# Expert choice in a diffusion trunk kernel: the threshold search on transposed affinities, with one counting compare and one min-max pick a step

## The chip, the cores and the metric

The kernel runs on one core of a Trainium2 chip. The metric is the device time of one execution in microseconds (us). Engines are named as in the profile: PE is TensorE, PEld its weight load, DVE VectorE, ACT ScalarE, POOL GpSimd, SP SyncE, which here only issues DMAs.

## What is computed

One layer of a latent-token trunk: 2,048 tokens and 256 context tokens of width 1,024, windowed attention with 16 heads, then a mixture of 16 experts. Each expert takes its top 256 tokens by affinity, runs a SwiGLU network of width 2,048 on them, and its result, weighted by the affinity, is added back. The part that matters here is the choice of the tokens:

```python
def expert_choice_ffn(t, router, w1, w3, w2):
    bsz, n, dm = t.shape
    cap = max(1, EC_CAPACITY_FACTOR * n // N_EXPERTS)            # 256
    aff = jax.nn.softmax((t @ router).astype(jnp.float32), axis=-1)
    gate, idx = lax.top_k(jnp.swapaxes(aff, 1, 2), cap)
    xg = jax.vmap(lambda tb, ib: tb[ib])(t, idx)
    hid = jax.nn.silu(jnp.einsum("becd,edf->becf", xg, w1)) * jnp.einsum("becd,edf->becf", xg, w3)
    y = jnp.einsum("becf,efd->becd", hid, w2) * gate[..., None].astype(t.dtype)
    return jax.vmap(lambda yb, ib: jnp.zeros((n, dm), yb.dtype).at[ib.reshape(-1)].add(
        yb.reshape(-1, dm)))(y, idx)
```

All inputs are float32 and independent random numbers.

## The kernel before, in words

The program is a row of blocks, one after the other: `modulation`, `projection`, `attention`, `choice`, `experts`, `final_norm`. Between two blocks all engines meet at a barrier, so that nothing of a block starts before every engine has left the one before it. Inside a block each engine has its own list of instructions, written by hand, and the lists are tied by semaphores. The loops named `Fori` are loops on the chip.

`attention` leaves the affinities in `aff`, a tile of 128 partitions (token within a tile of tokens) by 16 tiles of tokens by 16 experts. It also leaves them beside the tokens in memory (`tok_scr`).

`choice` (L1123) turns them into a slot number for each token and expert. It first finds for each expert the bit pattern of its 256th largest affinity: positive floats order as their bits do, so 30 bits are tried from the highest down. One step (`try_bit`, L1186 to L1201) has this chain:

- DVE makes the candidate, `cand = best | bit` (L1189), compares all 256 affinities of a partition with it (`reach`, L1192), and sums the ones over the 16 tiles for each expert (`count`, L1195). Halving the bit (L1196) is beside the chain.
- PE sums over the partitions with a matrix of ones, into `ps_n` (L1240).
- DVE keeps the candidate where the sum is at least 256 (`kept`, L1198) and takes the maximum with `best` (L1201).

The first step is written out, the other 29 are a loop on the chip (`peeled`). Then `above` and `equal` (L1204, L1205) mark the tokens over and at the threshold, PE ranks them in two passes of 16 matmuls (L1231), and DVE makes `slot_of` (L1220, L1223).

`choice` also begins the stream of expert weights (`ExpertWeights`). SP loads three raw pieces of 2 MB (`load`, L1104), each of which gives two sub-pieces u. A sub-piece is split in two: ACT rounds it to `w_hi` (L1115), and the rest goes to `w_lo` (L1118). In `choice` that is ACT's and POOL's work for u = 0, 1, 2; in `experts` DVE makes each `w_lo`. A raw buffer is filled again once the two `w_lo` of its piece are made.

`experts` (L1251) starts with what is done once. SP loads a row of gates `row_g2` (L1331), POOL makes two tables of integers (L1341, L1342), and DVE turns them to 16 bits (L1419, L1420): `slots` holds 0 to 255, `token` the token numbers. Then for the first expert: DVE makes `one_hot` in one compare of 4,096 elements (`make_hot`, L1397), PE multiplies it with `token` in 32 matmuls of one column (`find`, L1468), DVE copies the token numbers out (`take_index`, L1406), POOL gathers the 256 tokens with two indirect DMAs (L1350), PE transposes them (L1478, four fills of four transposes), ACT and DVE split them into `xt_hi` and `xt_lo` (L1323, L1326), and PE begins the first expert's matmuls (L1529), 24 for each sub-piece, once all four fills are split. For each later expert the same work is spread over the expert before it, between the sub-pieces, by tables of u (`INDEX`, `TURN_X` and so on).

Of the kernel before, what the change touches and what calls it, by code (L numbers as in the profile page):

```python
# [29 lines left out]
P = 128  # L30
BANK = 512
# [1091 lines left out]
def choice(nc, d, const, stream, aff, slot_of):  # L1123
# [5 lines left out]
    NE = d.NT * d.E  # L1129
    with ExitStack() as ctx:  # L1130
# [5 lines left out]
        bit = sb("bit", [P, 1], I32)  # L1136
        best = sb("best", [P, d.E])
        cand = sb("cand", [P, d.E])
        kept = sb("kept", [P, d.E])
        reach = sb("reach", [P, d.NT, d.E], BF16)  # L1140
# [6 lines left out]
        ps_n = psum("ps_n", [P, BANK])  # L1147
        ps_r = psum("ps_r", [P, BANK])
        made, started = sem("made4"), sem("started")
        tried, compared, counted, summed, judged, raised, halved = (sem("tried"), sem("compared"), sem("counted"),  # L1150
                                                                    sem("summed4"), sem("judged"), sem("raised"), sem("halved"))
        masks_done, count_done, above_summed, missing_done = sem("masks_done"), sem("count_done"), sem("above_summed"), sem("missing_done")
        ranked, early_done, chosen_done, placed, slots_mid, slots_done = (sem("ranked"), sem("early_done"), sem("chosen_done"),
                                                                          sem("placed"), sem("slots_mid"), sem("slots_done"))
        block = ctx.enter_context(nc.Block())
# [4 lines left out]
        @block.sync  # L1160
        def _(sp):
            for n in range(stream.RAW):
                stream.load(sp, 0, n)

        @block.scalar
        def _(act):
            for u in range(stream.RING):
                stream.convert(act, 0, u, "hi")

        @block.gpsimd  # L1170
        def _(pool):
            pool.memset(ones[:], 1.0).then_inc(made, 1)
            pool.memset(upto[:], 1.0).then_inc(made, 1)
            pool.wait_ge(made, 2)
            pool.affine_select(out=upto[:], in_=upto[:], compare_op=ALU.is_ge, fill=0.0, base=0,
                               pattern=[[1, P]], channel_multiplier=-1).then_inc(made, 1)
            for u in range(stream.RING):
                stream.convert(pool, 0, u, "lo")

        @block.vector  # L1180
        def _(dve):
            dve.memset(bit[:], 1 << (NB - 1)).then_inc(started, 1)
            dve.memset(best[:], 0.0).then_inc(started, 1)
            dve.wait_ge(started, 2)

            def try_bit(i):  # L1186
                wait(dve, raised, i)
                wait(dve, halved, i)
                dve.tensor_tensor(cand[:].bitcast(I32), best[:].bitcast(I32), bit[:].broadcast_to([P, d.E]),  # L1189
                                  ALU.bitwise_or).then_inc(tried, 1)  # L1190
                dve.wait_ge(tried, i + 1)
                dve.tensor_tensor(reach[:], aff[:], over_tiles(cand[:]), ALU.is_ge).then_inc(compared, 1)  # L1192
                dve.wait_ge(compared, i + 1)
                with nc.allow_low_precision(reason="counts up to 16 are exact"):
                    dve.tensor_reduce(count[:], reach[:].rearrange("p t e -> p e t"), AX_X, ALU.add).then_inc(counted, 1)  # L1195
                dve.tensor_scalar(bit[:], bit[:], 1, None, ALU.logical_shift_right).then_inc(halved, 1)  # L1196
                dve.wait_ge(summed, i + 1)
                dve.scalar_tensor_tensor(out=kept[:], in0=ps_n[:, 0:d.E], scalar=float(d.CAP), in1=cand[:],  # L1198
                                         op0=ALU.is_ge, op1=ALU.mult).then_inc(judged, 1)
                dve.wait_ge(judged, i + 1)  # L1200
                dve.tensor_tensor(best[:], best[:], kept[:], ALU.max).then_inc(raised, 1)  # L1201
            peeled(dve, NB, try_bit)
            dve.wait_ge(raised, NB)
# [6 lines left out]
            dve.tensor_scalar(missing[:], ps_n[:, 0:d.E], -1.0, float(d.CAP), ALU.mult, ALU.add).then_inc(missing_done, 1)  # L1210
# [42 lines left out]
def experts(nc, d, io, scratch, const, stream, slot_of):  # L1253
# [10 lines left out]
    with ExitStack() as ctx:  # L1264
# [129 lines left out]
        def _(dve):  # L1394
# [30 lines left out]
            for f in FILLS_X:  # L1425
                split_fill(dve, -1, f, "lo")
# [299 lines left out]
```

## Time and profile before

| what | before |
|---|---|
| time, median of 3 runs | 3795.37 us (3794.72 to 3795.73) |
| span of the profiled execution, first to last instruction | 3793.6 us |
| what lies around the span, by the median | 1.8 us |
| PE busy | 3459.8 us, 91% of the span |
| DVE busy | 2080.8 us, 55% |
| ACT busy | 1497.5 us, 39% |
| POOL busy | 793.9 us, 21% |
| choice, from the barrier before it to `slot_of` | 1338.1 to 1423.2 us |
| from there to the first matmul of the first expert | 1423.2 to 1446.3 us |

The profiled execution has no time of its own beside its span; it is set beside the median. A share of busy time is a mean over the stages of the program. Two stages have to be read apart here: the choice, in which PE is nearly idle, and the experts, in which it is busy from end to end.

### The profile page before, as it was taken

How to read it: one execution, taken by the hardware profiler on the slowest of the kernel's cores; microseconds unless marked ns; L12 is line 12 of the kernel's file. 1: busy time of each engine (PE TensorE's matmuls, PEld its weight loads, DVE VectorE, ACT ScalarE, POOL GpSimd, SP SyncE). 2: the span in 40 equal slices, each digit the busy share in tenths (PEclk: the TensorE clock that was granted, in tenths of full speed). 3: DMA queues.
4: the chain of work that ended last, by engine and by line, in shares of the span. 5: the costliest groups of instructions: out<-in, count | busy, mean ns of one | idle time of the engine just before them, and what ended most of it. 6: DMA issues, size and time to landing. Idle time of an engine off the chain costs nothing. (4 is left out here: it accounts for less than half of the span.)

```text
span 3793.6 us, 49261 instructions
## 1 busy us (share of the span) xinstructions
PE 3459.8 (91%) x17279; PEld 2752.9 (73%) x17279; DVE 2080.8 (55%) x2371; ACT 1497.5 (39%) x1832; POOL 793.9 (21%) x592
## 2 busy tenths in 40 slices
PE   4999789999999817999999999999999999999990
PEld 1888567777777616888888888888888888888870
DVE  2555466666666464545545555555555555545546
ACT  1222355555555303343343343344334333334331
POOL 2334126555555510000000000000000000000005
PEclk8999789999999958999999999999999999999995
DMA  7445533332332124556556556656656656656535
GB/s 244 132 151 174 175 89 93 96 100 91 105 97 91 62 78 164 195 193 203 193 188 199 192 184 200 200 181 208 197 185 201 199 177 199 199 178 206 194 101 196
DMA packets 339615, 617.34 MB, mean 163 GB/s; under 512 B 17988, under 2 KB 104036, under 8 KB 337508
## 3 DMA queue, kind: packets, MB, share of 16 engines
q1 hardware_dynamic: 313448, 569.69, 44.4%
q0 software_dynamic: 9216, 33.82, 4.0%
q10 hardware_dynamic: 16896, 13.11, 1.1%
q8 instruction: 33, 0.54, 0.1%
q14 instruction: 22, 0.18, 0.0%
HBM read 543.54 MB, written 73.04 MB: 163 GB/s over the span
## 5 line engine op out<-in xcount | busy, mean ns | idle before, releaser
L1118 DVE TENSOR_TENSOR w_lo<-raw,w_hi 128x2048 fp32r<-128x2048 f32 x381 | 873.3, 2292 | 1063.5 <-ACT w_hi L1115 1063.5
L1115 ACT ACTIVATE w_hi<-raw 128x2048 fp32r<-128x2048 f32 x384 | 735.7, 1916 | 1362.5 <-PE ps_a L1529 721.4
L1366 POOL DMA_INDIRECT res_scr<-y,index_out x32 | 73.1, 2284 | 1858.6 <-DVE y L1415 1737.7
L1529 PE MATMUL ps_b<-w_hi,xt_hi 128*128 128x512 f32 x1024 | 407.9, 398 | 0.0
L1529 PE MATMUL ps_a<-w_hi,xt_hi 128*128 128x512 f32 x1024 | 405.7, 396 | 1.4 <-DVE xt_lo L1326 1.4
L1529 PE MATMUL ps_a<-w_hi,xt_lo 128*128 128x512 f32 x1024 | 404.1, 395 | 0.0
L1529 PE MATMUL ps_b<-w_hi,xt_lo 128*128 128x512 f32 x1024 | 404.1, 395 | 0.0
L1529 PE MATMUL ps_a<-w_lo,xt_hi 128*128 128x512 f32 x1024 | 404.0, 395 | 0.0
L1529 PE MATMUL ps_b<-w_lo,xt_hi 128*128 128x512 f32 x1024 | 403.9, 394 | 0.0
L886 DVE TENSOR_TENSOR pt_lo<-ps_pt,pt_hi 128x512 fp32r<-128x512 f32 x320 | 219.2, 689 | 154.0 <-ACT pt_hi L788 152.0
L872 DVE TENSOR_REDUCE neg_max<-ps_s 128x1 f32<-128x641 f32 x256 | 209.8, 820 | 118.2 <-PE ps_s L980 118.0
L740 POOL TENSOR_SCALAR prob<-prob,inv 128x641 f32<-128x641 f32 x256 | 200.9, 805 | 345.5 <-DVE inv L879 345.5
L788 ACT ACTIVATE pt_hi<-ps_pt 128x512 fp32r<-128x512 f32 x320 | 191.0, 598 | 208.0 <-PE ps_pt L990 204.3
L780 ACT ACTIVATE prob<-ps_s,neg_max 128x641 f32<-128x641 f32 x256 | 203.2, 794 | 139.7 <-DVE neg_max L872 139.6
L1529 PEld LDWEIGHTS ps_a<-w_hi,xt_hi 128*128 128x128 f32 x1024 | 192.7, 188 | 46.5 <-DVE xt_lo L1326 1.7
L1529 PEld LDWEIGHTS ps_a<-w_hi,xt_lo 128*128 128x128 f32 x1024 | 192.7, 188 | 45.7
L1529 PEld LDWEIGHTS ps_b<-w_hi,xt_lo 128*128 128x128 f32 x1024 | 192.7, 188 | 45.3
L1529 PEld LDWEIGHTS ps_a<-w_lo,xt_hi 128*128 128x128 f32 x1024 | 192.8, 188 | 44.8
L1529 PEld LDWEIGHTS ps_b<-w_lo,xt_hi 128*128 128x128 f32 x1024 | 192.9, 188 | 43.3
L1529 PEld LDWEIGHTS ps_b<-w_hi,xt_hi 128*128 128x128 f32 x1024 | 192.8, 188 | 43.3
L1529 PE MATMUL ps_a<-w_hi,ht_hi 128*128 128x512 f32 x512 | 204.3, 399 | 0.0
L1529 PE MATMUL ps_a<-w_lo,ht_hi 128*128 128x512 f32 x512 | 203.4, 397 | 0.0
(208 smaller groups left out, 6348.7 us busy)
## 6 DMA issues: line engine op xcount, KB each, us to landing
raw<-in_moe_w SPq DMA_DIRECT2D x192, 2048.0 KB, 8.0
k_in<-kt_scr SPq DMA_DIRECT2D x64, 384.0 KB, 4.2
ada_raw<-in_ada_w SPq DMA_DIRECT2D x16, 1024.0 KB
qt_scr<-qt_out SPq DMA_DIRECT2D x16, 1024.0 KB, 4.7
q_in<-qt_scr SPq DMA_DIRECT2D x64, 256.0 KB, 3.6
v_in<-v_scr SPq DMA_DIRECT2D x64, 192.0 KB, 3.6
ada_raw<-in_ada_w SPq DMA_DIRECT2D x4, 2048.0 KB, 17.3
x_in<-in_x SPq DMA_DIRECT2D x16, 512.0 KB, 5.7
```

The costliest lines, as they stand in the source:

```text
L740: last = pool.tensor_scalar(prob[pg][:, h, :], prob[pg][:, h, :], inv[pg][:, h:h + 1], 1.0, ALU.mult, ALU.mult)
L780: act.activation(prob[g][:, h, :], ps_s[h % 2][:, W0:C1 + 1], ACT.Exp, bias=neg_max[g % 2][:, h:h + 1], accum_out=total[g][:, h:h + 1]).th ...
L788: act.activation(pt_hi[b][:], ps_t[b][:], ACT.Copy).then_inc(pt_hi_done, 1)
L872: dve.tensor_reduce(neg_max[g % 2][:, h:h + 1], ps_s[h % 2][:, W0:C1 + 1], AX_X, ALU.max, negate=True).then_inc(maxed, 1)
L886: dve.tensor_tensor(pt_lo[b][:], ps_t[b][:], pt_hi[b][:].bitcast(F32), ALU.subtract).then_inc(pt_lo_done, 1)
L1115: eng.activation(self.w_hi[b][:], src, ACT.Copy).then_inc(self.w_hi_done, 1)
L1118: eng.tensor_tensor(self.w_lo[b][:], src, self.w_hi[b][:].bitcast(F32), ALU.subtract).then_inc(self.w_lo_done, 1)
L1366: pool.indirect_dma_start(scratch["res"], bass.IndirectOffsetOnAxis(ap=index_out[s][:], axis=0), y[:, s, :], None, compute_op=ALU.add).the ...
L1529: last = pe.matmul(acc[:, s, :], x[:, k0 + k, rows], w[b][:, k, :], start=(first and k == 0 and i == 0), stop=(stop and k == KH - 1 and i ...
```

## The change

The search is made on the transposed affinities. PE transposes `aff` into `ps_at`, and DVE copies it to `aff_t`: there a partition is one expert and one of 8 groups of token tiles, and holds 256 affinities. The candidate is now one number for each partition. A step is:

- DVE compares the 256 affinities with the candidate, and the same instruction sums the ones into `found`, by its accumulator (`accum_out`).
- PE adds a constant, by a matmul of one row and one column, and the sum of `found` over the 8 partitions of the expert, by the matrix `same` (4 where two partitions belong to one expert). The result is 4 x (count - 255): at least 4 where 256 or more reach the candidate, 0 or less elsewhere. Affinities are below 4.
- DVE has meanwhile made the two next candidates, for either outcome (one `bitwise_or` of two elements). One instruction with `min` and `max` then picks the threshold and the next candidate by that result.

The two `option` tiles take turns. The 30 steps are written out in place of a loop. After them the threshold is spread over a 128x128 tile, transposed by PE and copied to `best`; from `above` on the choice is as before.

Beside that: POOL makes the tables' integers during the choice and ACT turns them to 16 bits; SP loads `row_g2` during the choice; POOL makes no `w_lo` there. In `experts` the first `one_hot` is made in 16 compares of 256 elements, and PE starts on it after every four. DVE makes `w_lo` of u = 0 and 1 behind `take_index`, ahead of the four fills of `xt_lo`, and that of u = 2 behind them. PE begins u = 0 of each expert when two of the four fills are split, and u = 1 when all are.

```diff
-def choice(nc, d, const, stream, aff, slot_of):
+def choice(nc, d, io, scratch, const, stream, aff, slot_of, tables):
...
+    LIFT = 4.0
+    PER = P // d.E
...
         def _(sp):
             for n in range(stream.RAW):
                 stream.load(sp, 0, n)
+            sp.dma_start(row_g2[:], scratch["mod"][0:1, 5 * d.D:6 * d.D].broadcast_to([P, d.D])).then_inc(row_loaded, 16)
+            sp.wait_ge(row_loaded, 16)
...
         def _(act):
             for u in range(stream.RING):
                 stream.convert(act, 0, u, "hi")
+            act.wait_ge(iotas, 2)
+            act.activation(slots[:], slots_i[:], ACT.Copy).then_inc(tables_done, 1)
+            act.activation(token[:], token_i[:], ACT.Copy).then_inc(tables_done, 1)
...
+            pool.memset(offset[:], -LIFT * (d.CAP - 1)).then_inc(made, 1)
...
-            for u in range(stream.RING):
-                stream.convert(pool, 0, u, "lo")
+            pool.iota(slots_i[:], [[1, d.CAP]], base=0, channel_multiplier=0).then_inc(iotas, 1)
+            pool.iota(token_i[:], [[P, d.NT]], base=0, channel_multiplier=1).then_inc(iotas, 1)
...
         def _(dve):
-            dve.memset(bit[:], 1 << (NB - 1)).then_inc(started, 1)
-            dve.memset(best[:], 0.0).then_inc(started, 1)
-            dve.wait_ge(started, 2)
-
-            def try_bit(i):
...
-            peeled(dve, NB, try_bit)
-            dve.wait_ge(raised, NB)
+            dve.tensor_reduce(mod_e[:], const["ident"][:].rearrange("p (a e) -> p e a", e=d.E), AX_X,
+                              ALU.add).then_inc(same_made, 1)
+            dve.wait_ge(same_made, 1)
+            dve.tensor_scalar(same[:], copies(mod_e[:], 1, PER), LIFT, None, ALU.mult).then_inc(same_made, 1)
+            dve.memset(option[0][:, 3:4], 0.0).then_inc(branched, 1)
+            dve.memset(option[0][:, 1:2].bitcast(I32), 1 << (NB - 1)).then_inc(branched, 1)
+            dve.wait_ge(aff_turned, 1)
+            dve.tensor_copy(aff_t[:], ps_a[:]).then_inc(aff_moved, 1)
+            dve.wait_ge(aff_moved, 1)
...
+            for i in range(NB):
+                opt = option[i % 2]
+                if i == 0:
+                    dve.wait_ge(branched, 2)
+                else:
+                    dve.wait_ge(judged, i)
+                dve.tensor_scalar(reach[:], aff_t[:], opt[:, 1:2], 0.0, ALU.is_ge, ALU.add,
+                                  accum_out=found[:]).then_inc(counted, 1)
+                dve.tensor_scalar(opt[:, 0:4:2].bitcast(I32), opt[:, 1:4:2].bitcast(I32),
+                                  (1 << (NB - 2 - i)) if i < NB - 1 else 0, None, ALU.bitwise_or).then_inc(branched, 1)
+                dve.wait_ge(branched, i + 3)
                 dve.wait_ge(summed, i + 1)
-                dve.scalar_tensor_tensor(out=kept[:], in0=ps_n[:, 0:d.E], scalar=float(d.CAP), in1=cand[:],
-                                         op0=ALU.is_ge, op1=ALU.mult).then_inc(judged, 1)
...
+                dve.scalar_tensor_tensor(out=option[(i + 1) % 2][:, 1:4:2], in0=opt[:, 0:2], scalar=ps_n[i % 2][:, 0:1],
+                                         in1=opt[:, 2:4], op0=ALU.min, op1=ALU.max).then_inc(judged, 1)
+            dve.wait_ge(judged, NB)
+            dve.tensor_copy(best_wide[:], option[NB % 2][:, 3:4].broadcast_to([P, P])).then_inc(widened, 1)
+            dve.wait_ge(best_turned, 1)
+            dve.tensor_copy(best[:], ps_a[:, 0:d.E]).then_inc(best_done, 1)
+            dve.wait_ge(best_done, 1)
...
         def _(pe):
+            for j in range(2):
+                last = pe.transpose(ps_a[:, j * P:(j + 1) * P],
+                                    aff[:, j * PER:(j + 1) * PER, :].rearrange("p t e -> p (t e)"), const["ident"][:])
+            last.then_inc(aff_turned, 1)
...
+            for i in range(NB):
+                wait(pe, judged, i - 1)
+                pe.matmul(ps_n[i % 2][:, 0:1], ones[0:1, :], offset[:], start=True, stop=False)
                 pe.wait_ge(counted, i + 1)
-                wait(pe, judged, i)
-                pe.matmul(ps_n[:, 0:d.E], ones[:], count[:], start=True, stop=True).then_inc(summed, 1)
-            peeled(pe, NB, count_all)
+                pe.matmul(ps_n[i % 2][:, 0:1], same[:].rearrange("p a e -> p (a e)"), found[:],
+                          start=False, stop=True).then_inc(summed, 1)
+            pe.wait_ge(widened, 1)
+            pe.wait_ge(aff_moved, 1)
+            pe.transpose(ps_a[:, 0:P], best_wide[:], const["ident"][:]).then_inc(best_turned, 1)
...
-def experts(nc, d, io, scratch, const, stream, slot_of):
+def experts(nc, d, io, scratch, const, stream, slot_of, tables):
...
-            dve.wait_ge(counted, 2)
-            dve.tensor_copy(slots[:], slots_i[:]).then_inc(tables_done, 1)
-            dve.tensor_copy(token[:], token_i[:]).then_inc(tables_done, 1)
-            dve.wait_ge(tables_done, 2)
-            dve.wait_ge(row_loaded, 16)
-            make_hot(0)
+            for t in range(d.NT):
+                dve.tensor_scalar(one_hot[:, t, :], slots[:], slot_of[:, t, 0:1], None, ALU.is_equal).then_inc(hot_first, 1)
+            dve.wait_ge(hot_first, d.NT)
+            dve.sem_inc(hot, 1)
             take_index(0)
+            for u in range(2):
+                convert(dve, 0, u, "lo")
             for f in FILLS_X:
                 split_fill(dve, -1, f, "lo")
+            for u in range(2, RING):
+                convert(dve, 0, u, "lo")
...
-            pe.wait_ge(tables_done, 2)
-            find(0)
+            for s in range(NS):
+                for t in range(d.NT):
+                    if s == 0 and t % 4 == 0:
+                        pe.wait_ge(hot_first, t + 4)
+                    last = pe.matmul(ps_i[:, s:s + 1], one_hot[:, t, s * P:(s + 1) * P], token[:, t:t + 1],
+                                     start=(t == 0), stop=(t == d.NT - 1))
+            last.then_inc(indexed, 1)
...
+                        if u < 2:
+                            pe.wait_ge(lo_done, FILLS * e + d.KD // 4 * (u + 1))
                         if u == 0:
-                            pe.wait_ge(lo_done, FILLS * e + d.KD // 2)
```

The order of instructions, at the three places that the prediction speaks of. On DVE, one turn of the search's loop before, then the change's lead-in and first written-out step:

```order
L1189 TENSOR_TENSOR cand<-best,bit 128x16 [waits halved,raised]
L1191 REGISTER_ALU
L1192 TENSOR_TENSOR reach<-aff,cand 128x256 [waits tried]
L1195 TENSOR_REDUCE count<-reach 128x16 [waits compared]
L1196 TENSOR_SCALAR bit<-bit 128x1
L1198 SCALAR_TENSOR_TENSOR kept<-ps_n,cand 128x16 [waits summed4]
L1201 TENSOR_TENSOR best<-best,kept 128x16 [waits judged]
L76 REGISTER_ALU
L76 COMPARE_AND_BRANCH
```

```order
L1202 TENSOR_SCALAR same_bf<-mod_e 128x128 [waits same_made]
L1203 MEMSET option 128x1
L1204 MEMSET option 128x1
L1206 COPY aff_t<-ps_at 128x256 [waits aff_turned]
L1217 TENSOR_SCALAR reach,found<-aff_t,option 128x256 [waits branched,aff_moved]
L1219 TENSOR_SCALAR option<-option 128x2
L1223 SCALAR_TENSOR_TENSOR option<-option,ps_n 128x2 [waits summed4,branched]
```

Six instructions of DVE a step have become three, five links of its chain two, and the register and branch instructions are gone.

On DVE again, from the start of the experts' block to the first expert's u = 0, before and in the change:

```order
L1419 CAST slots<-slots_i 128x256 [waits iotas]
L1420 CAST token<-token_i 128x16
L1397 TENSOR_TENSOR one_hot<-slots,slot_of 128x4096 [waits row_loaded,tables_done]
L1406 CAST index<-ps_i 128x1 [waits indexed]
L1406 CAST index<-ps_i 128x1
L1326 TENSOR_TENSOR xt_lo<-ps_et,xt_hi 128x512 [waits e_hi_done] x4
L1435 COPY gate<-xg 128x2 [waits gathered]
```

```order
L1445 TENSOR_SCALAR one_hot<-slots,slot_of 128x256 x16
L1431 CAST index<-ps_i 128x1 [waits hot_first,indexed]
L1431 CAST index<-ps_i 128x1
L1118 TENSOR_TENSOR w_lo<-raw,w_hi 128x2048 [waits ew_hi_done] x2
L1356 TENSOR_TENSOR xt_lo<-ps_et,xt_hi 128x512 [waits e_hi_done] x4
L1118 TENSOR_TENSOR w_lo<-raw,w_hi 128x2048 [waits ew_hi_done]
L1463 COPY gate<-xg 128x2 [waits gathered]
```

The casts and the wait for `row_g2` are gone from here, and three `w_lo` have come, two of them ahead of `xt_lo`.

On PE, the search's end in the change, where each step has two matmuls in place of one:

```order
L1271 MATMUL ps_n<-found,same_bf 128x1 [waits counted]
L1269 MATMUL ps_n<-offset_bf,ones_bf 128x1 [waits judged]
L1271 MATMUL ps_n<-found,same_bf 128x1 [waits counted]
L1275 MATMUL ps_at<-ident,best_wide 128x128 [waits aff_moved,widened]
```

The matmul of the constant stands ahead of the wait for the step's count, and waits only for the pick two steps back.

## Rows read from the trace of the kernel before

**Rows 1.** The page: busy time of each engine, with share of the span.

```profile
PE 3459.8 (91%) x17279; PEld 2752.9 (73%) x17279; DVE 2080.8 (55%) x2371; ACT 1497.5 (39%) x1832; POOL 793.9 (21%) x592
```

**Rows 2.** Stretches: length, busy us of PE, PEld, DVE, ACT, POOL, granted clock, DMA.

```profile
1368.00:1378.00 10.00, 0.93 (x5) 0.52 (x5) 7.48 (x27) 0.00 (x0) 0.00 (x0) 0.50 0.00 0
1600.00:1744.00 144.00, 143.97 (x673) 116.71 (x672) 77.40 (x50) 56.53 (x42) 7.43 (x6) 1.00 0.60 198
```

**Rows 3.** Timeline of the search: start us, us, engine, line; first `cand`, last step, two masks.

```profile
1338.28 0.17 DVE L1189 TENSOR_TENSOR cand<-best,bit 128x16 int32<-128x16 int32 x1
...
1413.98 0.17 DVE L1189 TENSOR_TENSOR cand<-best,bit 128x16 int32<-128x16 int32 x1 [0.25 <-DVE best L1201]
1414.19 0.43 DVE L1192 TENSOR_TENSOR reach<-aff,cand 128x256 bf16<-128x256 f32 x1
1414.65 0.61 DVE L1195 TENSOR_REDUCE count<-reach 128x16 bf16<-128x256 bf16 x1
1415.31 0.20 PE L1240 MATMUL ps_n<-count,ones_bf 128*128 128x16 bf16 x1 [2.01 <-DVE count L1195]
1415.55 0.17 DVE L1198 SCALAR_TENSOR_TENSOR kept<-ps_n,cand 128x16 f32<-128x16 f32 x1 [0.23 <-PE ps_n L1240]
1415.96 0.43 DVE L1204 TENSOR_TENSOR above<-aff,best 128x256 bf16<-128x256 f32 x1
1416.31 0.42 DVE L1205 TENSOR_TENSOR equal<-aff,best 128x256 bf16<-128x256 f32 x1
```

**Rows 4.** Timeline of the search where POOL makes `w_lo`.

```profile
1348.01 13.43 POOL L1118 TENSOR_TENSOR w_lo<-raw,w_hi 128x2048 fp32r<-128x2048 f32 x3 [8.95 <-ACT w_hi L1115]
...
1348.79 3.77 DVE L1201 TENSOR_TENSOR best<-best,kept 128x16 f32<-128x16 f32 x1
...
1357.06 4.67 DVE L1192 TENSOR_TENSOR reach<-aff,cand 128x256 bf16<-128x256 f32 x1
```

**Rows 5.** Groups by line: forms near those that the change brings (busy, mean ns).

```profile
L457 DVE TENSOR_SCALAR ada_sum<-ada_raw,c_act 128x256 f32<-128x256 f32 x16 | 5.5, 344 | 0.0
...
L825 ACT ACTIVATION_READ_ACCUMULATOR lg_exp<-ps_y,lg_max 128x1 f32 x16 | 3.2, 198 | 0.0
```

**Rows 6.** Timeline from `slot_of` to the first expert's first matmul.

```profile
1422.95 0.29 DVE L1223 TENSOR_SCALAR slot_of<-slot_of 128x256 f32<-128x256 f32 x1
...
1427.75 4.42 DVE L1397 TENSOR_TENSOR one_hot<-slots,slot_of 128x4096 f16<-128x4096 f16 x1 [3.35 <-DMA row_g<-mod_scr]
...
1432.32 0.99 PE L1468 MATMUL ps_i<-token,one_hot 128*128 128x1 f16 x32 [9.87 <-DVE one_hot L1397]
1433.35 0.23 DVE L1406 CAST index<-ps_i 128x1 uint32<-128x1 f32 x2 [1.18 <-PE ps_i L1468]
1434.58 1.24 POOL L1350 DMA_INDIRECT xg<-tok_scr,index  x1 [10.59 <-DVE index L1406]
1436.12 0.95 POOL L1350 DMA_INDIRECT xg<-tok_scr,index  x1 [0.30 <-issue]
...
1441.40 3.51 PE L1478 MATMUL ps_et<-ident,xg 128*128 128x128 f32 x16 [8.09 <-DMA xg<-tok_scr,index]
...
1444.03 0.69 DVE L1326 TENSOR_TENSOR xt_lo<-ps_et,xt_hi 128x512 fp32r<-128x512 f32 x1 [0.16 <-ACT xt_hi L1323]
...
1446.32 0.51 PE L1529 MATMUL ps_a<-w_hi,xt_hi 128*128 128x512 f32 x1 [1.41 <-DVE xt_lo L1326]
```

**Rows 7.** Timeline later, at an expert's start, DVE alone.

```profile
1735.20 2.29 DVE L1118 TENSOR_TENSOR w_lo<-raw,w_hi 128x2048 fp32r<-128x2048 f32 x1 [1.77 <-ACT w_hi L1115]
```

**Rows 8.** The same stretch, POOL alone.

```profile
1733.96 1.61 POOL L1366 DMA_INDIRECT res_scr<-y,index_out  x1 [115.68 <-DVE y L1415]
1735.88 3.06 POOL L1366 DMA_INDIRECT res_scr<-y,index_out  x1 [0.30 <-issue]
```

**Rows 9.** The page: queue of instruction fetches; landing of a raw piece.

```profile
q8 instruction: 33, 0.54, 0.1%
...
raw<-in_moe_w SPq DMA_DIRECT2D x192, 2048.0 KB, 8.0
```

More of the change, by code:

```diff
@@ L1135, in choice @@
         upto = sb("upto_bf", [P, P], BF16)
-        bit = sb("bit", [P, 1], I32)
+        mod_e = sb("mod_e", [P, d.E])
+        same = sb("same_bf", [P, PER, d.E], BF16)
+        offset = sb("offset_bf", [1, 1], BF16)
+        aff_t = sb("aff_t", [P, NE])
+        reach = sb("reach", [P, NE], BF16)
+        found = sb("found", [P, 1], BF16)
+        option = [sb(f"option{b}", [P, 4]) for b in range(2)]
+        best_wide = sb("best_wide", [P, P])
         best = sb("best", [P, d.E])
-        cand = sb("cand", [P, d.E])
-        kept = sb("kept", [P, d.E])
-        reach = sb("reach", [P, d.NT, d.E], BF16)
         count = sb("count", [P, d.E], BF16)
@@ L1184, in _ @@
-            dve.wait_ge(started, 2)
-            def try_bit(i):
[L1187 to L1196, printed above, removed]
-                dve.wait_ge(summed, i + 1)
-                dve.scalar_tensor_tensor(out=kept[:], in0=ps_n[:, 0:d.E], scalar=float(d.CAP), in1=cand[:],
-                                         op0=ALU.is_ge, op1=ALU.mult).then_inc(judged, 1)
-                dve.wait_ge(judged, i + 1)
-                dve.tensor_tensor(best[:], best[:], kept[:], ALU.max).then_inc(raised, 1)
@@ L1209, in _ @@
             dve.wait_ge(above_summed, 1)
[L1210 removed]
+            dve.tensor_scalar(missing[:], ps_n[0][:, 0:d.E], -1.0, float(d.CAP), ALU.mult, ALU.add).then_inc(missing_done, 1)
             dve.wait_ge(missing_done, 1)
@@ L1245, in _ @@
             pe.wait_ge(judged, NB)
-            pe.matmul(ps_n[:, 0:d.E], ones[:], count[:], start=True, stop=True).then_inc(above_summed, 1)
+            pe.matmul(ps_n[0][:, 0:d.E], ones[:], count[:], start=True, stop=True).then_inc(above_summed, 1)
             pe.wait_ge(chosen_done, 1)
             rank(chosen).then_inc(placed, 1)
-def experts(nc, d, io, scratch, const, stream, slot_of):
+def experts(nc, d, io, scratch, const, stream, slot_of, tables):
     KH, RING, FC, HF, SUBS = stream.KH, stream.RING, stream.FC, stream.HF, stream.SUBS
@@ L1513, in body @@
                             wait(pe, y_done, 2 * NS * e)
-                        elif first:
+                        elif first and u > 2:
                             c = u // 4
```

35 lines of the change are left out of this document (18 added, 17 removed).

## The prediction

> **What bounds the kernel now.** I read the page first. PE is busy for 91% of the span [rows 1], but that is a mean over stages, so the stretches come next [rows 2]. In the experts PE works 143.97 of 144 us at full clock (1.00, the 2.4 GHz level). In the search it works 0.93 of 10 us, at 0.50, the 1.2 GHz level, and DVE 7.48. Two things follow. What the choice and the start of the first expert give up comes off the end one for one, because everything behind them is a row of experts bound by PE. And the changed wait at u = 0 and u = 1 of the *later* experts is worth nothing: there is no idle time for it to remove.
>
> The timeline of the search tells where its time goes [rows 3]. From the first `cand` at 1338.28 to `above` at 1415.96 are 77.68 us for 30 steps. The last step shows the chain: `cand` at 1413.98, `reach` 0.21 later, `count` 0.46 later, PE's matmul 0.66 later, `kept` 0.24 later, then 0.41 for `kept` and `best` together, and in the loop 0.25 more before the next `cand`. Not all steps are alike: while POOL makes `w_lo`, 13.43 us for three, DVE's small instructions take 3.77 and 4.67 us where a `reach` takes 0.43, with one like them between [rows 4]. From the start of `best` at 1348.79 to the end of `reach` at 1361.73 are 12.94 us, for work that takes 0.17 + 0.25 + 0.64 in a clean step: 11.9 us lost. The other 65.8 us make 2.19 a step.
>
> Behind the search the path runs through `slot_of`, `one_hot`, `find`, the gather, the transposes and the fills to the first matmul at 1446.32 [rows 6].
>
> **The step.** No row shows a DVE compare with an accumulator. Its bounds:
> - A compare of 128x256 with one number per partition takes 0.344 us at the least, the form of L457 [rows 5]. At the most the elements run at the pace of `reach`, 0.43, and L457's extra for the pointer comes on top, 0.344 - 0.29 (`slot_of`, the same size with a constant [rows 6]) = 0.05: 0.48. I take 0.48, since the sum needs every element in one chain.
> - The accumulator's result may cost nothing, or a full read like ACT's, 0.198 [rows 5]. A DVE instruction that waits for nothing starts 0.08 before the end of the one ahead (`equal`, 0.35 behind the start of `above`, which takes 0.43 [rows 3]), so a short read adds little: I take 0.06. `found` is there after 0.54 (0.34 to 0.68).
>
> The Trainium skill (SBUF — State Buffer, "Who interferes with whom") excludes the `tensor_scalar` form that writes its accumulator from the modes that use both ports; by that 0.48 would be the value, and no row here tests it.
>
> Then PE begins 0.05 later (`count` ends at 1415.26, the matmul starts 0.05 later), and DVE's pick 0.24 after that [rows 3]. The pick costs what `kept` does, 0.205 start to start, and 0.05 for its pointer: 0.26 (0.21 to 0.30). Sum: 0.54 + 0.05 + 0.24 + 0.26 = **1.09 us a step**, 0.83 by the low ends, 1.27 by the high ones. The loop's 0.25 is gone. Two things I cost at nothing: the two-element `bitwise_or` runs in the 0.29 us of PE's turn, and PE's matmul of the constant stands ahead of its wait for `found`. Without that cover each would add at most 0.2 a step.
>
> **Ahead and behind the 30 steps.** The two transposes take 3.51 / 16 = 0.22 each [rows 6] and some 0.3 until DVE sees them; the copy from PSUM takes 0.43 like `reach`. The matrix `same` is made meanwhile. Lead-in: 1.0 us more than today's memsets (0.8 to 1.5). Behind them come a spread of 128x128 (0.3), a transpose (0.3) and a copy of 16 columns (0.2): 0.8 us (0.6 to 1.2). The search takes 1.0 + 30 x 1.09 + 0.8 = 34.5 in place of 77.68: **43.2 us less**, of which 11.9 are the collision with POOL. That one goes because POOL makes no `w_lo` there.
>
> **The first `one_hot`.** Today `slot_of` ends at 1423.24 and `one_hot` at 1432.17; between them lie the barrier, the casts and a wait of 3.35 us for `row_g2` [rows 6]. All but the barrier leave the path: the integers go to POOL, idle in the search; the casts to ACT, idle behind its third `w_hi`; `row_g2` to SP behind three raw pieces of 8.0 us each [rows 9]. That is done by some 30 us into a choice that should last about 42. SP now waits for it ahead of the barrier, and were it late, every engine would wait there. With the barrier at 0.35, the 16 compares start at 1423.6. Each has L457's form; they overlap by 0.08 as `above` and `equal` do, so 0.26 each, or 4.2 us, ending at 1427.9: **4.3 us less**. Bounds: 0.19 each (3.0 us) if 16-bit elements help, 0.40 (6.4 us) at `reach`'s pace. By the Trainium skill (VectorE: DVE Perf Modes, "The perf-mode tier table") 16-bit `tensor_scalar` in SBUF runs at 4 elements a cycle, which by estimate would make it 3.1 us. `find` has 12 of its 32 matmuls behind it by then, at 0.99 / 32 each: **0.4 us less**.
>
> **The gather.** Here the change puts something in the way. DVE starts two `w_lo` right behind `take_index`, 1433.5 to 1438.0 on today's clock, and POOL issues the two gathers from 1434.58 [rows 6]. Later in the trace a `w_lo` runs from 1735.20 to 1737.49 [rows 7]. The indirect DMA that POOL starts before it takes 1.61 us, the one that starts under it takes 3.06 and ends at 1738.94, that is 1.45 after the `w_lo` [rows 8]. So POOL waits for DVE's instruction to end. Then the first gather runs from 1435.8 to 1437.05, the second starts at 1437.35, waits until 1438.0 and ends at 1438.95, against 1437.07 today: 1.9 us late, between 0 and 3.4 (both held to the end of the second `w_lo`). For the next raw piece, which now starts beside the gather, I add 0.4 (0 to 1). **2.3 us more.**
>
> **The first matmul.** It now waits for two fills. The second `xt_lo` ends at 1444.72, PE's transposes at 1444.91; the matmul came at 1446.32 [rows 6]: **1.3 us less**. The `w_lo` of u = 0 and 1 end 5 us before the first `xt_lo` wants DVE. That of u = 2 has the matmuls of u = 0 and 1 as cover: a sub-piece has 24, at no less than 144 / 673 = 0.21 us each [rows 2], so 5.1 us. POOL's and SP's queues lose what stood ahead of their first work. The fourth raw piece is issued at 1438, behind the second `w_lo`, in place of behind `row_g2`; it lands 8 us later, and its first user is sub-piece 6, whose `w_hi` can start only when the fourth sub-piece is done, at 1465 or later. PE's clock, 0.50 in the search, is 1.00 in the experts [rows 2]; the transposes ahead of the first matmul stay, so I take its rise as unmoved.
>
> **Sum.** 43.2 + 4.3 + 0.4 + 1.3 - 2.3 = 46.9. The profiled span, 3793.6, becomes 3746.7. The median lies 1.8 above that span, so I forecast **3748.5 us**.
>
> **Rivals.**
> - *The step costs its low bounds*, 0.83: two elements a cycle and a free accumulator. 7.8 us less: 3740.7. For it: L457's pace. Against: a sum is one chain. 0.13.
> - *The step costs its high bounds*, 1.27, by a full accumulator read or a constant's matmul that does not run ahead. 5.4 us more: 3753.9. For it: ACT's 0.198. 0.16.
> - *The gather is not held by `w_lo`*: 1.9 less, 3746.6. Against it stands the 3.06 of [rows 8]; for it, that the row is a scatter, not a gather. 0.15. By the Trainium skill (SBUF — State Buffer, "Who interferes with whom") a `tensor_tensor` takes only the read side of the shared pair while making descriptors needs the write side, so it would not stall them. The trace disagrees, 3.06 against 1.61.
> - *Slower: the written-out steps wait for their own code.* Place: DVE's and PE's lists in the search, which loop today. Price: a packet of the instruction queue holds 0.1% of 16 engines' 3793.6 us over 33 packets, 1.8 us [rows 9]. One awaited in every step gives 30 x 1.84 = 55 us, so 3803.7. It decides from 46.9 / 30 = 1.56 us a step on. Against it: a packet is 0.54 MB / 33, 16 KB, and a step adds five instructions. 0.02, and 0.01 for a wait near 1.56 that leaves the time where it was.
> - That the collision stays although POOL's `w_lo` are gone I count out: POOL has no other work in the search.
>
> **The numbers.** Forecast 0.53, the rest as above. The range reaches from the low step with a gather that is not held (3740.7 - 1.9) to the high step with 4 us of late gather, slow `one_hot` and lead-in on top (3753.9 + 4): 3739 to 3758. A measurement here can tell 0.2%, 7.6 us, from no change: faster 0.97, same 0.01, slower 0.02.
>
> **What would show it.** Right: compares 1.09 apart from start to start (0.48 each), no DVE instruction over 0.6 us in the search, `above` some 34.5 us after the first instruction; 16 compares in 4.2 us; the second gather ending 1.9 later behind the index than now; the first matmul before the fourth `xt_lo`; the experts as long as now. Wrong: idle DVE time put down to "issue" in the search, a step over 1.3, or a wait of PE for `w_hi` or `w_lo` in the first expert.

## The result and the profile after

| | before | change |
|---|---|---|
| median of 4 runs | 3795.55 us (3794.72 to 3798.83) | 3738.37 us (3737.85 to 3738.82) |
| ratio | | 0.9845, 95% interval 0.9834 to 0.9857 |
| span of the profiled execution | 3793.6 us | 3736.9 us |
| `choice` starts (POOL's first row in it) | 1338.06 | 1339.09 |
| from there to the last instruction on `slot_of` | 84.9 | 42.6 |
| from there to `take_index` | 10.4 | 4.6 |
| from there to the first expert's first matmul | 13.0 | 15.3 |
| from there to the last matmul of the last expert | 2245.4 | 2233.4 |
| from there to the end | 101.8 | 101.9 |

The change is 57.2 us faster, 10.1 us more than forecast and just outside the range. The table says where: the two profiled spans differ by 56.7 us, which is 42.3 in the search, 5.8 on the way to `take_index`, 2.3 lost on the way to the first matmul, and 12.0 won inside the experts, where nothing was to be won. Those four come to 57.8. The other 1.1 went the other way: the choice started 1.0 us later, behind a part of the program that is the same in both, and the way to the end took 0.1 more.

The timeline of DVE in the search, one step and the next, answers to [rows 3]:

```profile
1340.29 0.48 DVE L1217 TENSOR_SCALAR_CACHE_REDUCE reach<-aff_t,option 128x256 bf16<-128x256 f32 x1
1340.69 0.09 DVE L1217 DVE_READ_ACCUMULATOR reach<-aff_t,option 128x1 bf16 x1
1340.69 0.16 DVE L1219 TENSOR_SCALAR option<-option 128x2 int32<-128x2 int32 x1
1341.14 0.23 DVE L1223 SCALAR_TENSOR_TENSOR option<-option,ps_n 128x2 f32<-128x2 f32 x1 [0.29 <-PE ps_n L1271]
1341.40 0.48 DVE L1217 TENSOR_SCALAR_CACHE_REDUCE reach<-aff_t,option 128x256 bf16<-128x256 f32 x1
...
1364.62 0.23 DVE L1223 SCALAR_TENSOR_TENSOR option<-option,ps_n 128x2 f32<-128x2 f32 x1 [0.63 <-PE ps_n L1271]
```

A step is 1.10 to 1.12 us from compare to compare, but for one: in the 22nd the pick starts 0.36 us late, at 1364.62, and the step takes 1.46. It is the same step in the other runs of the written-out search, and the runs don't say what holds it. With it the mean of the steps is 1.11. The accumulator's read is a row of its own and ends only 0.01 behind the compare. PE's matmul starts 0.54 behind the compare's start, DVE's pick 0.31 later, the next compare 0.26 after that. No DVE instruction of the search takes over 0.48 us.

The timeline of all engines from the first `one_hot` to the first matmul answers to [rows 6]:

```profile
1382.28 3.23 DVE L1445 TENSOR_SCALAR one_hot<-slots,slot_of 128x256 f16<-128x256 f16 x16 [0.33 <-PEq L1135]
...
1386.29 0.22 DVE L1431 CAST index<-ps_i 128x1 uint32<-128x1 f32 x2 [0.79 <-PE ps_i L1523]
1386.43 4.48 DVE L1118 TENSOR_TENSOR w_lo<-raw,w_hi 128x2048 fp32r<-128x2048 f32 x2
1387.52 2.31 POOL L1375 DMA_INDIRECT xg<-tok_scr,index  x1 [47.29 <-DVE index L1431]
1390.13 1.60 POOL L1375 DMA_INDIRECT xg<-tok_scr,index  x1 [0.30 <-issue]
1390.94 0.37 SPq L1104 DMA_DIRECT2D raw<-in_moe_w  x1
...
1398.20 3.44 PE L1506 MATMUL ps_et<-ident,xg 128*128 128x128 f32 x16 [11.95 <-DMA xg<-tok_scr,index]
...
1401.58 0.50 PE L1563 MATMUL ps_a<-w_hi,xt_hi 128*128 128x512 f32 x1
```

The indirect DMAs take 2.31 and 1.60 us in place of 1.24 and 0.95, both under DVE's `w_lo`, and end 1.7 us later behind `take_index`. The transposes, which wait for the tokens, then start 6.5 us behind the end of the second, where it was 4.3, with SP's raw piece issued 0.8 us behind its start. They begin 11.91 us behind `take_index`; before it was 8.05, so they are 3.9 us late.

The experts' own pace is read best from ACT's `w_hi`: each waits for PE to be done with a sub-piece. Its timeline in the change, two rows of the first product (w1, w3), then two of the second (w2):

```profile
1489.38 1.92 ACT L1115 ACTIVATE w_hi<-raw 128x2048 fp32r<-128x2048 f32 x1 [2.67 <-PE ps_b L1563]
1494.98 1.92 ACT L1115 ACTIVATE w_hi<-raw 128x2048 fp32r<-128x2048 f32 x1 [3.69 <-PE ps_b L1563]
...
1507.10 1.92 ACT L1115 ACTIVATE w_hi<-raw 128x2048 fp32r<-128x2048 f32 x1 [3.79 <-PE ps_a L1563]
1512.54 1.91 ACT L1115 ACTIVATE w_hi<-raw 128x2048 fp32r<-128x2048 f32 x1 [3.53 <-PE ps_a L1563]
```

and two rows of the same place of the second product in the kernel before:

```profile
1551.65 1.92 ACT L1115 ACTIVATE w_hi<-raw 128x2048 fp32r<-128x2048 f32 x1 [3.74 <-PE ps_a L1529]
1557.26 1.92 ACT L1115 ACTIVATE w_hi<-raw 128x2048 fp32r<-128x2048 f32 x1 [3.69 <-PE ps_a L1529]
```

A sub-piece of 24 matmuls takes 5.44 us in w2 now, and took 5.61. In w1 and w3 it takes 5.60. The later experts' `one_hot` give the period. Their group in the change, with the starts of the first and the last:

```profile
L1422 DVE TENSOR_TENSOR one_hot<-slots,slot_of x15: 4418/4418/4421, 1411.7 to 3368.6; 128x4096 f16<-128x4096 f16 x15
```

From 1411.7 to 3368.6 are 14 experts, 139.78 us each. Before, the same rows lie 140.51 apart. So the gain is a pace: PE was never idle in either kernel, but its matmuls follow each other faster in one of the two products. From the starts of PE's weight loads, w2 takes 46.69 us an expert (median) where it took 47.68, and w1 and w3 together 93.09 where they took 92.83. The net gain of 0.74 us an expert is 11.8 over the 16, nearly all of the 12.0.

### The profile page after: what moved, and what is told of

Its sections match the earlier page's. It is cut to its first block and busy times, and to the rows that moved or that the text cites. A ratio compares the mean times of both kernels' runs of the same rounds, so it can differ in the third digit from the quotient of the medians.

```text
span 3736.9 us, 49071 instructions
## 1 busy us (share of the span) xinstructions
PE 3451.0 (92%) x17312; PEld 2752.4 (74%) x17312; DVE 2050.6 (55%) x2332; ACT 1497.7 (40%) x1834; POOL 784.0 (21%) x590
## 5 line engine op out<-in xcount | busy, mean ns | idle before, releaser
L1563 PE MATMUL ps_b<-w_hi,ht_hi 128*128 128x512 f32 x512 | 200.5, 392 | 0.0
```

Of the source, the lines that this page charges most:

```text
L1563: last = pe.matmul(acc[:, s, :], x[:, k0 + k, rows], w[b][:, k, :], start=(first and k == 0 and i == 0), stop=(stop and k == KH - 1 and i ...
```

## The theories

PE's instructions of the second product are the same in both kernels. Two things about them are not. The change sets its five tables (`slots`, `slots_i`, `token`, `token_i`, `row_g2`) aside ahead of the experts' tiles, so that `xg`, `xt`, `hid`, `ht`, `y` and `one_hot` lie 5,728 bytes (per partition, as all sizes here) higher in SBUF (theory P, the place). And PE's list has other instructions ahead of it and two other waits (theory Q, the list). In the allocation of the built programs, the start of the tiles that PE reads, in bytes modulo 256:

| tile | before | change |
|---|---|---|
| `w_hi`, `w_lo` (moving), all three of each | 224 | 224 |
| `xt_hi`, `xt_lo` (stationary in w1, w3) | 96 | 192 |
| `ht_hi`, `ht_lo` (stationary in w2) | 128 | 224 |

Each matmul reads at a multiple of 512 bytes from the start of its tiles, so the starts tell the distance for all of them. Only `ht` in the change starts where `w` does, and only it is fast. That gives P a sharper form, R: PE is fast where its two tiles start at the same place modulo 256 bytes, wherever that is, and equally slow at all other distances. The rival to it is that 224 itself is a good address.

## Experiments

The kernel before was timed again beside each group of runs. Its medians there were 3796.40, 3797.95 and 3796.59 us, against 3795.55 beside the change, and the choice started anywhere from 1337.5 to 1342.1 us in the profiled runs. So a difference of 1 to 2 us between medians of different groups shows little by itself; the small effects below rest on their stretches.

**The place alone, in the kernel before.**

```diff
         with ExitStack() as moe:
             stream = ExpertWeights(nc, d, io, moe)
+            tables = {"slots": ..., "slots_i": ..., "token": ..., "token_i": ..., "row_g2": ...}
             choice(nc, d, const, stream, aff, slot_of)
-            experts(nc, d, io, scratch, const, stream, slot_of)
+            experts(nc, d, io, scratch, const, stream, slot_of, tables)
```

The same five tiles are no longer set aside inside `experts`; those lines are left out here.

> The kernel before, with the five table tensors set aside ahead of the experts' tiles as the change does, nothing else. In the changed kernel one expert takes 139.78 us from one_hot to one_hot against 140.52, all of it in the second product (w2): 24 matmuls of a sub-piece are 0.227 apart there against 0.2335. Theory P (the place of ht_hi, ht_lo and xt in SBUF sets the pace): 139.78 us an expert, 11 to 12 us less in all, about 3784. Theory Q (PE's own list sets it: the new waits at u = 0 and 1, or where its code lies): 140.52 an expert, 3795.

Measured: 3784.20 us against 3796.40 of before in the same runs, ratio 0.9966 (0.9954 to 0.9979). Its `one_hot` rows are 139.77 us apart, and at the place of the two rows of before above, a sub-piece of w2 takes 5.44 us:

```profile
1556.09 1.92 ACT L1115 ACTIVATE w_hi<-raw 128x2048 fp32r<-128x2048 f32 x1 [3.78 <-PE ps_a L1525]
1561.53 1.91 ACT L1115 ACTIVATE w_hi<-raw 128x2048 fp32r<-128x2048 f32 x1 [3.52 <-PE ps_a L1525]
```

Theory Q falls: this kernel has the instructions of the kernel before, in the same order, and differs only in where they read and write.

**The old place modulo 2,048, in the change.**

```diff
+        pad = sb("pad", [P, 104])
         xg = sb("xg", [P, NS, d.D + d.E])
```

> The changed kernel with 416 bytes set aside ahead of xg, so that the experts' tiles lie 6144 bytes above their old places, a multiple of 2048, in place of 5728. P, with a pattern that repeats within 2048 bytes: 140.5 us an expert, 11 to 12 us more than the change, about 3750, which is then the sum of the prediction. P with a longer pattern: some third value. Q: 139.78 an expert, 3738.

Measured: 3751.56 us (3750.61 to 3752.96), 140.58 an expert. The change with the old place is 13.2 us slower (13.0 from the first expert's first matmul to the last one's last), and 3.1 us above the forecast.

```profile
L1423 DVE TENSOR_TENSOR one_hot<-slots,slot_of x15: 4417/4418/4421, 1410.8 to 3378.9; 128x4096 f16<-128x4096 f16 x15
```

**Both stationary tiles where the moving ones start.**

```diff
+        pad = sb("pad", [P, 8])
         xg = sb("xg", [P, NS, d.D + d.E])
...
+        pad2 = sb("pad2", [P, 56])
         ht_hi = sb("ht_hi", [P, HF, d.CAP], F32R)
```

> The changed kernel with 32 bytes set aside ahead of xg and 224 more ahead of ht_hi, so that xt_hi, xt_lo, ht_hi and ht_lo all start at 224 modulo 256, as w_hi and w_lo do. In the traces so far only ht of the changed kernel does that, and only there the matmuls are 0.227 apart; xt at 96 or 192 and ht at 128 give 0.2325 to 0.2335. P in this form: w1 and w3 fall to 0.227 too, 0.006 x 384 = 2.4 us an expert, 37 us in all, about 3701. P in another form: w13 moves by under 0.001, w2 may lose its gain. Q: the time of the change, 3738.

Measured: 3700.75 us (3698.31 to 3703.78), ratio 0.9746 (0.9729 to 0.9762). 256 unused bytes a partition are worth 37.6 us, nearly as much as the new search, which won 42.3. Of them 37.3 lie between the first and the last matmul of the experts. ACT's timeline in w1 and w3 shows it, 5.44 us a sub-piece where it was 5.60:

```profile
1489.88 1.92 ACT L1115 ACTIVATE w_hi<-raw 128x2048 fp32r<-128x2048 f32 x1 [2.57 <-PE ps_b L1565]
1495.32 1.92 ACT L1115 ACTIVATE w_hi<-raw 128x2048 fp32r<-128x2048 f32 x1 [3.52 <-PE ps_b L1565]
```

**Distance or address.** In this kernel `w` was moved as well, `xt` with it, and `ht` left at 224.

```diff
+        self.pad = sb("pad0", [P, 16])
         self.w_hi = [sb(f"w_hi{b}", [P, self.KH, BANK], F32R) for b in range(self.RING)]
...
+        pad = sb("pad", [P, 8])
         xg = sb("xg", [P, NS, d.D + d.E])
...
+        pad2 = sb("pad2", [P, 40])
         ht_hi = sb("ht_hi", [P, HF, d.CAP], F32R)
```

> The changed kernel with w_hi and w_lo moved up by 64 bytes (they start at 32 modulo 256), xt moved so that it starts at 32 too, and ht left at 224. Theory R (what counts is that stationary and moving operand start at the same place modulo 256): w1 and w3 at 0.227, w2 slow, at 0.2325 to 0.234. Theory A (224 itself is the good place of the stationary operand): w2 at 0.227, w1 and w3 slow.

Measured: 3704.83 us, in a single run. ACT's timeline, two rows in w1 and w3, then two in w2:

```profile
1446.81 1.92 ACT L1116 ACTIVATE w_hi<-raw 128x2048 fp32r<-128x2048 f32 x1 [3.52 <-PE ps_b L1566]
1452.25 1.92 ACT L1116 ACTIVATE w_hi<-raw 128x2048 fp32r<-128x2048 f32 x1 [3.52 <-PE ps_a L1566]
...
1504.26 1.92 ACT L1116 ACTIVATE w_hi<-raw 128x2048 fp32r<-128x2048 f32 x1 [3.77 <-PE ps_a L1566]
1509.75 1.92 ACT L1116 ACTIVATE w_hi<-raw 128x2048 fp32r<-128x2048 f32 x1 [3.57 <-PE ps_a L1566]
```

w1 and w3 run at 5.44 us a sub-piece, 0.2267 a matmul, with `xt` and `w` both at 32, so 224 is nothing special. w2, with `ht` still at 224, left 0.2267. But it went to 5.49 a sub-piece, 0.2289 a matmul, not to the 0.2325 or more that I expected of an unequal place: R holds in that equal places are fast, not in that all others are alike.

**Other distances.** Two kernels with other pads: `xt` 64 and `ht` 32 bytes behind `w` (pads of 24 and 48 floats), and 96 and 192 (32 and 16 floats).

> The changed kernel with xt 64 bytes and ht 32 bytes behind w modulo 256. Seen so far: 0 gives 0.2267, 128 gives 0.2326, 160 (ht at 128) and 224 (xt at 192) give 0.2333. If only equal places are fast: both stages at 0.232 to 0.234. If the pace repeats every 64 bytes: w1 and w3 at 0.227 (but then 128 would have been fast too, so I do not expect it). If it worsens with distance, these two lie between 0.2267 and 0.2333.

> The changed kernel with xt 96 bytes and ht 192 bytes behind w modulo 256, w at its place. In the run with w moved by 64, ht at 224 was 192 behind w and ran at 0.2289. If only the distance counts: w2 at 0.2289 here too, although both addresses differ; xt at 96, which no run has tried, at 0.2326 to 0.2333 like the other unequal ones.

Measured in a single run each: 3755.49 and 3748.04 us. All distances of the study, with the time from one weight load of PE to the next, as the mean over twelve of them and the median of these means over the trace, worked out from the starts in the traces:

| start of stationary less start of moving tile, modulo 256 | us from matmul to matmul | seen at |
|---|---|---|
| 0 | 0.2267 | `ht` in the change; `xt` and `ht` in two kernels; `xt` with `w` moved |
| 32 | 0.2333 | `ht` |
| 64 | 0.2333 | `xt` |
| 96 | 0.2343 | `xt` |
| 128 | 0.2328 (0.2317 to 0.2333, by the stretch) | `xt` before |
| 160 | 0.2333 | `ht` before |
| 192 | 0.2289 | `ht`, at two different addresses |
| 224 | 0.2333 | `xt` in the change |

The second row of 192 was foreseen from the first: what counts is the distance.

**The gather, the first of two: `w_lo` behind its issue.**

```diff
             take_index(0)
+            dve.wait_ge(index_kept, 1)
             for u in range(2):
                 convert(dve, 0, u, "lo")
```

> The changed kernel with one more wait: DVE begins the two w_lo of the first expert when POOL has issued its gathers and kept the index. After the change the tokens land 11.9 us behind the start of take_index, against 8.1 before. Theory G (DVE's w_lo holds POOL's descriptor making for 1.7 us, and the raw piece that SP issues behind the second w_lo delays the landing by 2.1): the indirect DMAs take 1.2 and 0.95 again, landing 8.1 to 8.5 behind take_index, 3.4 to 3.8 us less, 3734.8. If only POOL is held and the landing is late for another reason: 1.7 us less. If neither: the same time, or up to 1 us more for a late w_lo.

Measured: 3735.35 us (3733.88 to 3736.16), 3.0 less than the change, or 3.9 when each is taken against the kernel before beside it. The timeline of all engines:

```profile
1387.79 0.22 DVE L1431 CAST index<-ps_i 128x1 uint32<-128x1 f32 x2 [0.79 <-PE ps_i L1524]
1389.02 1.24 POOL L1375 DMA_INDIRECT xg<-tok_scr,index  x1 [47.29 <-DVE index L1431]
1390.56 0.95 POOL L1375 DMA_INDIRECT xg<-tok_scr,index  x1 [0.30 <-issue]
1391.51 0.32 POOL L1383 COPY index_out<-index 128x1 uint32<-128x1 uint32 x2
1391.87 4.50 DVE L1118 TENSOR_TENSOR w_lo<-raw,w_hi 128x2048 fp32r<-128x2048 f32 x2 [3.85 <-POOL index_out L1383]
1395.54 3.68 PE L1507 MATMUL ps_et<-ident,xg 128*128 128x128 f32 x16 [7.79 <-DMA xg<-tok_scr,index]
1396.39 0.37 SPq L1104 DMA_DIRECT2D raw<-in_moe_w  x1
```

The indirect DMAs are back at 1.24 and 0.95, the transposes 7.8 us behind `take_index`. Both `w_lo` end at 1396.37, before the first `xt_lo` at 1397.33: the same work, hidden behind the landing and not behind the issue. But this run undoes two things at once: the raw piece, which waits for the two `w_lo`, is now issued at 1396.39, behind the tokens. The first matmul comes 4.2 us sooner behind the start of the choice than in the change, and 0.3 of that is lost again up to the last one.

**The gather, the second: the raw piece alone.**

```diff
         def _(sp):
+            sp.wait_ge(gathered, 16 * NS)
             def body(e, _):
```

> The changed kernel with SP waiting for the first gather's landing before it issues the fourth raw piece; the w_lo stay ahead. It splits the 4.2 us that the gather came late: POOL's indirect DMAs stay at 2.3 and 1.6 us (1.7 late), and the landing comes back to about 4.3 us behind their end if the raw piece was what delayed it: 2.1 to 2.5 us less, 3736. If the landing stays at 6.4, the raw piece is not the cause.

Measured: POOL's rows stay at 2.30 and 1.60 us, the transposes start 4.3 us behind them, and the first matmul comes 2.2 us sooner behind the start of the choice.

```profile
1387.88 2.30 POOL L1377 DMA_INDIRECT xg<-tok_scr,index  x1 [47.28 <-DVE index L1433]
1390.49 1.60 POOL L1377 DMA_INDIRECT xg<-tok_scr,index  x1 [0.30 <-issue]
...
1396.33 0.37 SPq L1104 DMA_DIRECT2D raw<-in_moe_w  x1
1396.36 3.68 PE L1508 MATMUL ps_et<-ident,xg 128*128 128x128 f32 x16 [9.74 <-DMA xg<-tok_scr,index]
```

So the 3.9 us by which the gather came late were two things, 1.7 of POOL held by DVE and 2.2 of the raw piece in the gather's way. The time fell by only 0.7, to 3737.63. The stretch behind the first matmul shows part of the reason, in busy time by stretch; its seventh figure is PE's granted clock:

```profile
1399.70:1403.00 3.30, 3.30 (x12) 2.63 (x11) 2.99 (x3) 0.72 (x2) 0.00 (x0) 0.66 1.04 400
```

The change has 1.00 in the 3.4 us behind its first matmul, this kernel 0.66, with 12 matmuls in place of 16: the clock was not yet at its 2.4 GHz level when the matmuls began, and 1.0 us was given back (11.13 us from first matmul to the next expert's `one_hot`, against 10.13). That leaves 1.2 of the 2.2. The other 0.5 is within what the start of the choice varies by.

**POOL's `w_lo` in the search again.**

```diff
             pool.iota(token_i[:], [[P, d.NT]], base=0, channel_multiplier=1).then_inc(iotas, 1)
+            for u in range(stream.RING):
+                stream.convert(pool, 0, u, "lo")
```

and DVE's three conversions ahead of the first expert left out.

> The changed kernel with POOL making the three w_lo during the search again, and DVE none ahead of the first expert. If the collision is with whatever DVE does, the search loses what it lost before, 11.9 us, and the gather gains 4.2 (it lands 7.8 behind take_index as in the kernel before): 3738.4 + 11.9 - 4.2 = 3746. If only DVE instructions with two SBUF inputs or in a two-port mode are held: the compare with the accumulator runs on, but each step has two such instructions, so the loss is the same within 1 us. If the new small instructions slip between POOL's: under 3 us lost, 3737.

Measured: 3747.65 us, 9.3 more than the change; the choice takes 11.5 us longer up to `slot_of`, and the gather is undisturbed. DVE's timeline there:

```profile
1349.46 0.48 DVE L1219 TENSOR_SCALAR_CACHE_REDUCE reach<-aff_t,option 128x256 bf16<-128x256 f32 x1
1349.86 0.09 DVE L1219 DVE_READ_ACCUMULATOR reach<-aff_t,option 128x1 bf16 x1
1349.86 4.05 DVE L1221 TENSOR_SCALAR option<-option 128x2 int32<-128x2 int32 x1
1353.94 4.41 DVE L1225 SCALAR_TENSOR_TENSOR option<-option,ps_n 128x2 f32<-128x2 f32 x1
1358.39 0.48 DVE L1219 TENSOR_SCALAR_CACHE_REDUCE reach<-aff_t,option 128x256 bf16<-128x256 f32 x1
```

Two-element instructions take 4.05 and 4.41 us here and 0.16 and 0.23 without POOL's `w_lo`, of which one takes 4.48 (13.43 us for three). The compare of 256 elements is not held, although POOL is busy from 1349.37 to 1362.80.

**PE's start, and the split `one_hot`.** The old wait for four fills at u = 0:

```diff
-                        if u < 2:
-                            pe.wait_ge(lo_done, FILLS * e + d.KD // 4 * (u + 1))
                         if u == 0:
+                            pe.wait_ge(lo_done, FILLS * e + d.KD // 2)
```

> The changed kernel with PE's old wait: u = 0 of each expert waits for all four fills. The prediction gives the earlier start 1.3 us, at the first expert only, so 3739.7; an expert still takes 139.78 us. Theory Q's remainder (that the new waits set part of the pace) would show as 140.5 an expert. Rival: PE's clock is not up yet at the early start, so that its first matmuls run at the lower level, and less than 1.3 us is lost by starting late.

Measured: 3740.84 us, 2.5 more than the change. From the first transpose to the first matmul are 4.8 us where the change has 3.4; an expert takes 139.77. The stretch gives 1.5. The other 1.0 is not shown: the kernel before was 2.4 us slower beside this group than beside the change. And `one_hot` in one instruction:

```diff
-            for t in range(d.NT):
-                dve.tensor_scalar(one_hot[:, t, :], slots[:], slot_of[:, t, 0:1], None, ALU.is_equal).then_inc(hot_first, 1)
-            dve.wait_ge(hot_first, d.NT)
-            dve.sem_inc(hot, 1)
+            make_hot(0)
```

> The changed kernel with the first one_hot in one instruction of 4,096 elements again, and PE waiting for all of it. 4.42 us in place of 3.23, and find with all 32 matmuls behind it in place of 20: 1.2 + 0.4 = 1.6 us more, 3740.0.

Measured: 3739.62 us, 1.3 more; from `slot_of` to `take_index` are 6.1 us where the change has 4.6, so the stretch gives 1.5.

**Both gains together.** The pads of 8 and 56 floats, and the wait for `index_kept`.

> Both edits together: xt and ht at 224 modulo 256 like w, and the two w_lo behind the gather's issue. The gains so far are 37.6 us for the places and 3.0 for the wait. Both act on different stretches (the experts' matmuls; the start of the first expert), so they should add: 3738.4 - 37.6 - 3.0 = 3697.8. If the earlier w_lo wait turns into a wait of PE at u = 0: 3700 or more.

Measured: 3696.49 us, median of 5 (3695.16 to 3698.97), ratio 0.9735 (0.9722 to 0.9748). That is 41.9 us under the change and the fastest kernel of the study.

## Why the prediction missed its range

By its own steps:

- **The step, 1.09 us.** Measured 1.10, and 1.11 in the mean with the one long step. The compare at 0.48 and the pick at 0.26 were right. In between two terms were off and nearly made up for each other, which was luck: `found` was there after 0.49, not 0.54, as the accumulator's read adds 0.01 and not 0.06; and the pick started 0.31 behind PE's matmul, not 0.24. So it starts 0.85 behind the compare, where the sum had 0.83. The Trainium skill (SBUF — State Buffer, "Who interferes with whom") has it that the form with the accumulator stays out of the modes that use both ports. The trace agrees twice: 0.479 us for 256 elements where L457, without the sum, takes 0.344, and no delay under POOL's `w_lo`.
- **The search, 43.2 us.** Measured 42.3 up to the last instruction on `slot_of`. The lead-in came to 1.2, as forecast (1.0 more than the 0.2 of today's memsets). The 30 steps took 33.4 where the sum had 32.7, the long step 0.36 of that. From the start of the last pick to `above` it is 1.26, of which 0.26 is the pick itself and 1.0 the rest, against 0.8.
- **The collision with POOL, 11.9 of it.** With it put back, the choice takes 11.5 longer.
- **The first `one_hot` and `find`, 4.3 and 0.4.** Measured 5.8 together. The 16 compares lie 0.20 apart, not 0.26, and take 3.23 us, not 4.2, which is nearly all of the difference. `find` was right: `take_index` starts 0.78 behind the end of `one_hot`, and 1.18 before. By the Trainium skill (VectorE: DVE Perf Modes, "The perf-mode tier table") 16-bit `tensor_scalar` goes four elements at a time, which I had set aside for the nearest row of 32-bit ones; the estimate by it was 3.1, close to the trace's 3.23.
- **The gather, 2.3 us late.** The term was too small: 3.9. POOL held by `w_lo` was right, 1.7 where I had 1.9. The rival that it would not be held is out, and with it the Trainium skill's inference (SBUF — State Buffer, "Who interferes with whom") that `tensor_tensor` leaves descriptor making alone: here the indirect DMA takes 2.31 us under it and 1.24 without. The raw piece beside the gather cost 2.2, where I took 0.4 without a row for it, and 1 at the most.
- **The first matmul, 1.3 us.** Measured 1.5.
- **The experts "as long as now".** This is the step that failed. I read PE's 143.97 of 144 us as a floor and asked only whether a wait would go. Busy time says that PE always had a matmul in flight, not how fast they follow each other: I took 144 / 673 = 0.21 us as the least for one, and from start to start they lay 0.233 apart. The change moved the experts' tiles by 5,728 bytes by setting the tables aside ahead of them. The prediction priced that at nothing, without a reason and with no rival for it, and it was worth 12.0 us; the run with the place alone shows it at 12.2 (ratio 0.9966), the one with the old place at 13.2 from the other side.

The other terms sum to 45.8 us by the traces (42.3 + 5.8 - 2.3), against the 46.9 of the forecast. That this is so close is in part luck: the search gave 0.9 less and the gather cost 1.6 more, `one_hot` gave 1.1 more and the first matmul 0.2. Without the moved tiles the time would have been some 3750, inside the range; the change with the old place measured 3751.56.

What stays open is how the distance acts. The runs don't separate PE's two reads from each other or from what else reads and writes SBUF then. Each pad moved other tiles along: `act_out` and `hid` with `xt`, `y` and `one_hot` with `ht`. Against these as the cause speaks that moving `w` (and `xt`) away from `ht` took w2 from 0.2267 to 0.2289, with `ht`, `y` and `one_hot` still at 224, but no run moved `ht` without `y` and `one_hot`. They don't say either why 192 lies between the fast and the slow ones, and the four distances of 32, 64, 96 and 192 rest on kernels that were run once each.

## What to carry to other kernels

A change that adds or moves a tile moves every tile behind it: print the addresses before and after, and where PE is bound by matmuls like these, with a new stationary tile each, compare the start of the stationary and the moving tiles modulo 256 before pricing anything else. A stage that is 100% busy still has a pace; read it from start to start. When work is moved off one engine's path, look at which neighbours' instructions it will then run under: the same two `w_lo` cost 1.7 us under the gather's issue and none under its landing, and the transfer that they released cost 2.2 more by starting beside the gather.

## What was not expected of the hardware

- Matmuls of 512 fp32r columns, each with its own weight load of 128x128, follow each other at 0.2267 us when stationary and moving tile start at the same place modulo 256 bytes, at 0.2289 with a distance of 192, and at 0.2328 to 0.2343 with the six others tried. 256 bytes of padding a partition are 1.0% of this kernel's time (37.6 of 3738.4 us).
- A DVE instruction of two elements is held by POOL's `tensor_tensor` for up to 4.4 us (4.41 where it takes 0.23), while one of 256 elements with one SBUF input and the accumulator runs through it at its 0.48 us.
- The accumulator's read, 0.085 us, is hidden but for 0.01 behind the compare.
